# Compressed probabilities turned for four heads at once, against four padded copies of the compressed values

## The chip, the core and the metric

The kernel runs on one core of a Trainium2 chip. The metric is device time in microseconds (us) of one execution, and the median of several. TensorE does the matrix work in the order of its program; VectorE, ScalarE, GpSimd (POOL) and SyncE (SP, which issues the weight DMAs) have queues of their own, and semaphores tie them together. SBUF is the working memory with 128 partitions; PSUM holds what TensorE writes, in 8 banks of 512 float32 columns per partition.

## What is computed

One layer of a hybrid decoder for 512 prompt tokens and 8 x 8 sample tokens: a combined projection, sparse attention with three branches beside a convolution module, a gated merge and an MLP. The change touches the prompt's compressed branch alone. Each of 8 query heads (2 key/value heads, 4 query heads to each) attends to 31 compressed blocks:

```python
kcmp = compress_blocks(kc, w_pk, b_pk)      # 31 blocks of 32 tokens, stride 16
vcmp = compress_blocks(vc, w_pv, b_pv)
...
s_c = jnp.einsum('bqgrd,bngd->bqgrn', q, kcmp)
p_c = masked_softmax(s_c, (cmp_end[None, :] <= t[:, None])[None, :, None, None, :])
o_c = jnp.einsum('bqgrn,bngd->bqgrd', p_c.astype(vcmp.dtype), vcmp)
...
return (gates[:, :, 0][..., None] * o_c + gates[:, :, 1][..., None] * o_s
        + gates[:, :, 2][..., None] * o_w)
```

All attention work is float32.

## The kernel before

The projection runs in stages `s`, one column tile of 128 weights each. SyncE loads a tile into `raw`, ScalarE casts it to a high part `wh` (L877), VectorE makes the low part `wl` (L1310), and TensorE multiplies in three products (L1760 to L1762). Between them VectorE also does the convolution's taps (L1377), ScalarE sigmoids and products, and some stages have an extra job: in `S_GSEL` VectorE selects the sample gates (L1442 to L1449), in `S_VC` TensorE turns the compressed values (`vcmpT`, 128 rows by 31 blocks) and ScalarE copies the result to `vcp` (31 blocks by 128 rows, L1055).

Then come the attention units, a list `UNITS` of 60: first the sample ones, then the prompt's query blocks q = 3, 2, 1, 0 of 128 tokens, for each head pair the selection and the window branch. A loop over n in each engine's program sets the order. TensorE does, for every second n: scores of pair p (`scores`, L2018 to L2056), some gate matmuls of the weights ahead (`gate`, L1760 to L1762, dealt out by the table `FILL`), the turning of the probabilities of pair p-2 (`turn`, L2070, a transpose for each 128 keys), more gate matmuls, and the values of pair p-3 (`values`). VectorE takes maxima and reciprocals and half of the copies out of PSUM, ScalarE the exponentials and the other half, POOL the scaling.

The compressed branch is worked in beside it, once for each query block, i = 0 to 3 for q = 3 to 0, counted back from that block's first unit `FIRST[q]`: scores of all 8 heads (`cmp_scores`, L1901, n = FIRST-8), softmax on VectorE (`cmp_soft`, `cmp_norm`) and ScalarE, which leaves the probabilities in `sm` (128 tokens, 8 heads, 31 blocks). Then `cmp_turn`: TensorE transposes `sm` head by head, four heads at n = FIRST-3 into bank 7 and the other four at FIRST-1 after VectorE has copied the first four to `pcT` (L1417, at FIRST-2 and FIRST). In `values`, a head's first unit pair (c = 1) starts its accumulation with the compressed values (L2091) and goes on with the window or selection values (L2097):

```python
nc.tensor.matmul(ps[rows, 6, cols[x]], vcp[:, rows],
                 pcT[:, (3 - q) % 2, g * G + r + x, :], start=(x == 0), stop=False)
```

The semaphores of this path are `pc_ok` (probabilities ready), `pct_full` (turned), `pct_ok` (copied), `vc_t` and `vc_ok` (values turned, copied).

Of the kernel before, what the change touches and what calls it, by code (L numbers as in the profile page):

```python
# [18 lines left out]
F32 = mybir.dt.float32  # L19
# [7 lines left out]
P = 128  # L27
# [3 lines left out]
DB, DT = 8, 8  # L31
# [183 lines left out]
def build_layer(nc, x_prompt, x_sample, cache_kv, state_kv_win, state_conv, state_ffn, page_table,  # L215
# [6 lines left out]
    with ctx:  # L222
# [47 lines left out]
        probs3 = at("probs3", [P, 512], F32, J + 2880)  # L270
        probs_at = [probs[:, 0, :], probs[:, 1, :], probs[:, 2, :], probs3[:, :]]
        pT = at("pT", [P, 3, 512], F32, I + 6144)
        pcT = at("pcT", [NCP, 2, HEADS, P], F32, I + 7680)
        sc = at("sc", [P, HEADS, NCP], F32, I + 9728)
        se = at("se", [P, HEADS, NCP], F32, I + 9728 + 256)
        sm = at("sm", [P, HEADS, NCP], F32, I + 9728 + 512)
        ext = at("ext", [P, CT, EXT], F32, J)
        yc = at("yc", [P, CT, NT], F32, J + CT * EXT + 8)

# [71 lines left out]
        gsel4 = small("gsel4", [P, 2, 6, G])  # L351
        gsel = small("gsel", [P, 2, 6])
        kcmp = small("kcmp", [P, KVH * NCP + DB * NCS])
        vcmpT = small("vcmpT", [P, NCP + DB * NCS])
        vcp = small("vcp", [NCP, P])
        vcs = small("vcs", [DB * NCS, P])
        qs = small("qs", [P, 2, P])
        cmax = small("cmax", [P, HEADS])
# [81 lines left out]
        cmp_ok = sem("cmp_ok")  # L440
        vc_t = sem("vc_t")
        vc_ok = sem("vc_ok")
        rsel_ok = sem("rsel_ok")
        gsel_mm = sem("gsel_mm")
        gsel_ok = sem("gsel_ok")
# [422 lines left out]
        def _(act):  # L868
# [39 lines left out]
            def cmp_bias(j):  # L908

                act.wait_ge(cmp_mm, j + 1)  # L910
                bk, c0 = 4, 256
                if j == 0:
                    act.wait_ge(const_ok, 2)
                    for g in range(KVH):
                        rows = slice(g * HD, (g + 1) * HD)
                        nc.scalar.activation(kcmp[rows, g * NCP:(g + 1) * NCP], ps[rows, bk, c0:c0 + NCP],
                                             ACT.Identity, bias=bphi[rows, j:j + 1]).then_inc(cmp_ok, 1)
                    dst = kcmp[:, KVH * NCP:]
                else:
                    nc.scalar.activation(vcmpT[:, 0:NCP], ps[:, bk, c0:c0 + NCP], ACT.Identity, bias=bphi[:, j:j + 1])\  # L920
                        .then_inc(cmp_ok, 1)
                    dst = vcmpT[:, NCP:]
                c0 += SEQ // CS
                nc.scalar.activation(
                    dst.rearrange("p (b n) -> p b n", n=NCS),
                    ps[:, bk, c0:c0 + DB * PAST // CS].rearrange("p (b n) -> p b n", b=DB)[:, :, 0:NCS],
                    ACT.Identity, bias=bphi[:, j:j + 1]).then_inc(cmp_ok, 1)
# [69 lines left out]
            for s in range(S_G0):  # L997


                act.wait_ge(slot_used, s + 1)  # L1000
                if s < S_G0 - 1:
                    hi(s + 2)
                e = s
                if s < S_KV:
                    if s % 2 == 0:
                        act.wait_ge(glu_p, s // 2)
                        act.wait_ge(glu_ok, s // 2)
                        nc.scalar.activation(sg[:, :], pair(e % 2), ACT.Sigmoid).then_inc(sg_ok, 1)
                elif s < S_Q:
                    nc.scalar.copy(kvT[:, KV_SLOT[s - S_KV], :], pair(e % 2)).then_inc(kv_ok, 1)  # L1010
                elif s < S_GATE:
                    nc.scalar.mul(qT[:, s - S_Q, :], pair(e % 2), HD ** -0.5).then_inc(q_ok, 1)
                elif s == S_GATE:
                    nc.scalar.activation(gT[:, :], pair(e % 2, m=24), ACT.Sigmoid).then_inc(gt_ok, 1)
                else:
                    nc.scalar.activation(g1[:, s - S_G1, :], pair(e % 2), ACT.Sigmoid).then_inc(g1_ok, 1)
                if s == S_CMP_K:
                    cmp_halves(0)
                if s == S_Q + 1:
                    cmp_halves(1)  # L1020
                if s == S_Q + 2:
                    cmp_bias(1)
                if s < S_KV:
                    past(2 * s)
                    past(2 * s + 1)
                if s == S_CMP_K + 1:
                    act.wait_ge(bphi_in, 64)
                    cmp_bias(0)
                if S_CMP_K < s < S_G0 - 1:
                    n = S_G0 - 2 - S_CMP_K  # L1030
                    conv_products(CW * (s - S_CMP_K - 1) // n, CW * min(s - S_CMP_K, n) // n)
                if s == S_CST:
                    state_rows_out()
                if s >= S_TOK and s < S_GATE:
                    kv_rows(s - S_TOK)
                    if s > S_TOK:
                        kv_rows_out(s - S_TOK - 1)
                if s == S_GATE - 1:
                    kv_rows(TT - 1)
                    kv_rows_out(TT - 2)  # L1040
                if s == S_GATE:

                    act.wait_ge(q_ok, G)
                    nc.scalar.copy(qs[:, :, :].rearrange("p h (b r t) -> p (h b) r t", r=G, t=DT),
                                   qT[:, :, SEQ:NT].rearrange("p r (b t) -> p b r t", t=DT)).then_inc(qs_ok, 1)
                if s == S_GTOK:

                    act.wait_ge(mid_t, 1)
                    nc.scalar.copy(gtok[:, 0:4, :], ps[:, 5, 0:96].rearrange("p (i c) -> p i c", c=24))\
                        .then_inc(gtok_ok, 1)  # L1050
                    nc.scalar.copy(gtok[0:NS, 4, :], ps[0:NS, 5, 96:120]).then_inc(gtok_ok, 1)
                if s == S_VC:

                    act.wait_ge(vc_t, 1)
                    nc.scalar.copy(vcp[:, :], ps[0:NCP, 6, 256:256 + P]).then_inc(vc_ok, 1)  # L1055
                    nc.scalar.copy(vcs[:, :], ps[0:DB * NCS, 6, 384:384 + P]).then_inc(vc_ok, 1)

            def gate_out(j):
# [247 lines left out]
        def _(dve):  # L1306
# [92 lines left out]
            def cmp_norm(i):  # L1399
                dve.wait_ge(ce_ok, i + 1)  # L1400
                if i >= 1:
# [4 lines left out]
                link(nc.vector.tensor_scalar(csum[:, :], csum[:, :], TINY, None, ALU.max))  # L1406
                link(nc.vector.reciprocal(csum[:, :], csum[:, :]))
                link(nc.vector.tensor_tensor(cgate[:, :], csum[:, :], gtok[:, 3 - i, 0:HEADS], ALU.mult))
                nc.vector.tensor_tensor(sm[:, :, :], se[:, :, :],
                                        cgate[:, :].unsqueeze(2).broadcast_to([P, HEADS, NCP]),  # L1410
                                        ALU.mult).then_inc(pc_ok, 1)

            def cmp_turn(i, hf):
                dve.wait_ge(pct_full, 2 * i + hf + 1)
                if i >= 2:
                    dve.wait_ge(pv_done, LAST[3 - (i - 2)] + 1)
                nc.vector.tensor_copy(pcT[:, i % 2, 4 * hf:4 * hf + 4, :].rearrange("p h t -> p (h t)"),  # L1417
                                      ps[0:NCP, 7, :]).then_inc(pct_ok, 1)

            for s in range(S_G0):  # L1420
                if s < S_G0 - 1:
# [17 lines left out]
                if s == S_GSEL:  # L1439

                    dve.wait_ge(gsel_mm, 1)
                    nc.vector.tensor_copy(rsel[:, :], ps[:, 5, 256:256 + G]).then_inc(rsel_ok, 1)  # L1442
                    dve.wait_ge(rsel_ok, 1)
                    for hf in range(2):
# [5 lines left out]
                                            gsel4[:, :, :, :].rearrange("p h c r -> p (h c) r"), AX.X, ALU.add)\  # L1450
                        .then_inc(gsel_ok, 1)
            dve.wait_ge(cst_out, 16 * (1 + DB))
            dve.wait_ge(gtok_ok, 2)
            for n in range(NU + 7):
                if n < NU:
# [28 lines left out]
                for i in range(4):  # L1484
# [2 lines left out]
                    if n == FIRST[3 - i] - 5:  # L1487
                        cmp_norm(i)
                    if n == FIRST[3 - i] - 2:
                        cmp_turn(i, 0)  # L1490
                    if n == FIRST[3 - i]:
                        cmp_turn(i, 1)
                for h in range(2):
                    cols = slice(h * HALF, (h + 1) * HALF)
                    c = n - LN_XC[h]
# [260 lines left out]
        def _(pe):  # L1756
# [150 lines left out]
            for s in range(S_G0):  # L1907
# [68 lines left out]
                if s == S_VC:  # L1976

                    pe.wait_ge(cmp_ok, 5)
                    nc.tensor.transpose(ps[0:NCP, 6, 256:256 + P], vcmpT[:, 0:NCP], ident[:, :])
                    nc.tensor.transpose(ps[0:DB * NCS, 6, 384:384 + P], vcmpT[:, NCP:], ident[:, :]).then_inc(vc_t, 1)  # L1980

            def gate(x0, x1):

# [10 lines left out]
                    if k == KT - 1:  # L1994
                        mm.then_inc(slot_used if h else g0_full, 1)

            def cmp_turn(i, hf):

                if hf == 0:
                    pe.wait_ge(pc_ok, i + 1)  # L2000
                else:
                    pe.wait_ge(pct_ok, 2 * i + 1)
                for h in range(4):
                    mm = nc.tensor.transpose(ps[0:NCP, 7, h * P:(h + 1) * P], sm[:, 4 * hf + h, :], ident[:, :])
                mm.then_inc(pct_full, 1)

            def scores(p):

# [66 lines left out]
            def values(p):  # L2075
# [8 lines left out]
                if q < 4:  # L2084
                    nr = heads_of(2 * p)
                    cols = [slice((r + x) * P, (r + x + 1) * P) for x in range(nr)]
                    if c == 1:
                        pe.wait_ge(pct_ok, 2 * (3 - q) + 2)
                        for x in range(nr):
                            for g, (rows, _, _) in enumerate(heads):  # L2090
                                nc.tensor.matmul(ps[rows, 6, cols[x]], vcp[:, rows],  # L2091
                                                 pcT[:, (3 - q) % 2, g * G + r + x, :], start=(x == 0), stop=False)
                    for x in range(nr):
                        for j in range(q + 1):
                            for rows, pt, v0 in heads:
# [20 lines left out]
                                     start=False, stop=(c == 2)).then_inc(pv_done, 1)  # L2116

            pe.wait_ge(g1_ok, KT - 1)
            pe.wait_ge(vc_ok, 2)
            pe.wait_ge(qs_ok, 1)  # L2120
            pe.wait_ge(val_in, 32 * NPG)
            gate(*fill_at(0, 0))
# [2 lines left out]
            for n in range(NU + 6):  # L2125
# [14 lines left out]
                for i in range(4):  # L2140
                    if n == FIRST[3 - i] - 8:
                        cmp_scores(i)
                    if n == FIRST[3 - i] - 3:
                        cmp_turn(i, 0)
                    if n == FIRST[3 - i] - 1:
                        cmp_turn(i, 1)


                for h in range(2):
# [215 lines left out]
```

## Time and profile before

| what | us |
|---|---|
| median of 3 runs (lowest, highest) | 930.14 (929.21, 930.69) |
| the profiled execution | 929.37 |
| its span, first to last instruction | 927.7 |
| TensorE busy, share | 905.4, 98% |
| VectorE busy, share | 568.2, 61% |
| ScalarE busy, share | 405.3, 44% |
| POOL busy, share | 227.1, 24% |

Busy TensorE includes the overlap of pipelined matmuls. The chain that ended last is on TensorE for 84% of the span and on VectorE for 7%. The profile writes a matmul's form as rows*columns of the weights, so 31*64 is a weight tile of 31 contraction rows and 64 columns; a float32 matmul that is no transpose appears as two records.

### The profile page before, as it was taken

To read this page: it belongs to the slowest core of one execution; us is meant where nothing else is said; L and a number is where in the kernel's file an instruction comes from. 1 tells how busy PE (TensorE), PEld (TensorE's weight loads), DVE (VectorE), ACT (ScalarE), POOL (GpSimd) and SP (SyncE) were. 2 spreads that over 40 slices of the span, in tenths; PEclk is the share of its full clock that TensorE was granted. 3 is DMA by queue.
4 is the path that set the end of the run, shared out by engine and by line. 5 is a ranking of instruction groups with operands and counts; after the bars stand their busy time and mean duration, and the time that the engine had idled before them with its cause. 6 is when DMAs were issued, how large, how long until landed. Compare 5 with 4: busy or idle time off the path is not lost.

```text
span 927.7 us, 17627 instructions
## 1 busy us (share of the span) xinstructions
PE 905.4 (98%) x6692; PEld 839.5 (90%) x6692; DVE 568.2 (61%) x1024; ACT 405.3 (44%) x763; POOL 227.1 (24%) x287
## 2 busy tenths in 40 slices
PE   8889999998999999999999999999999999999996
PEld 7889999997888888899889999999999998888885
DVE  6257698998566664578286676676766765123225
ACT  6423263645454545532265455554455544223112
POOL 5863253464433543132000111101111011000000
PEclk9999999999999999999999999999999999999999
DMA  9676543322200001352702322322223223222222
GB/s 270 155 200 210 115 92 85 103 69 70 55 24 1 24 24 47 110 152 76 177 13 70 90 71 87 90 72 86 79 79 90 82 76 102 80 86 91 89 70 102
DMA packets 111760, 85.10 MB, mean 92 GB/s; under 512 B 13586, under 2 KB 98458, under 8 KB 111640
## 3 DMA queue, kind: packets, MB, share of 16 engines
q1 hardware_dynamic: 105317, 66.83, 25.5%
q0 software_dynamic: 4624, 15.19, 6.0%
q10 hardware_dynamic: 1765, 2.32, 0.8%
q8 instruction: 38, 0.62, 0.3%
q14 instruction: 16, 0.13, 0.0%
HBM read 79.24 MB, written 7.18 MB: 93 GB/s over the span
## 4 chain that ended last, share of the span: by engine, by line
PE 84%; DVE 7%; POOL 3%; issue 2%; ACT 1%; DMA 1%; POOLq 0%; DVEq 0%; ACTq 0%
PE ps L1760 23%; PE ps L1762 22%; PE ps L1761 22%; DVE yc L1377 4%; PE ps L2097 2%; PE ps L2070 2%; DVE wl L1310 2%; PE ps L2030 1%; PE ps L2208 1%; PE ps L2210 1%; PE ps L1847 1%; PE ps L2018 1%; PE ps L2091 1%; DMA ptab<-in_page_table_dram 1%; ACT wh L877 1%
## 5 line engine op out<-in xcount | busy, mean ns | idle before, releaser
L1760 PE MATMUL ps<-z,wh 128*128 128x288 f32 x704 | 208.6, 296 | 0.5 <-DVE z L1641 0.5
L1761 PE MATMUL ps<-z,wh 128*128 128x288 f32 x704 | 207.7, 295 | 0.0
L1762 PE MATMUL ps<-z,wl 128*128 128x288 f32 x704 | 207.0, 294 | 0.0
L1310 DVE TENSOR_TENSOR wl<-raw,wh 128x1024 fp32r<-128x1024 f32 x66 | 87.6, 1328 | 155.2 <-ACT wh L877 155.2
L1760 PE MATMUL ps<-zh,wh 128*128 128x288 f32 (+1 forms) x560 | 172.7, 308 | 3.2 <-ACT g L1071 1.8
L877 ACT CAST wh<-raw 128x1024 fp32r<-128x1024 f32 x66 | 68.5, 1039 | 229.1 <-PE ps L1762 125.2
L1762 PE MATMUL ps<-zh,wl 128*128 128x288 f32 (+1 forms) x560 | 165.2, 295 | 0.0
L1761 PE MATMUL ps<-zl,wh 128*128 128x288 f32 (+1 forms) x560 | 165.2, 295 | 0.0
L1762 PEld LDWEIGHTS ps<-z,wl 128*128 128x128 f32 x704 | 132.6, 188 | 0.0
L1760 PEld LDWEIGHTS ps<-z,wh 128*128 128x128 f32 x704 | 131.9, 187 | 0.6 <-issue 0.6
L1761 PEld LDWEIGHTS ps<-z,wh 128*128 128x128 f32 x704 | 132.2, 188 | 0.0
L1377 DVE SCALAR_TENSOR_TENSOR yc<-ext,par,yc 128x512 f32<-128x512 f32 (+1 forms) x180 | 115.0, 706 | 0.0
L1760 PEld LDWEIGHTS ps<-zh,wh 128*128 128x128 f32 (+1 forms) x560 | 104.1, 186 | 6.2 <-ACT g L1071 2.3
L1761 PEld LDWEIGHTS ps<-zl,wh 128*128 128x128 f32 (+1 forms) x560 | 104.3, 186 | 0.5
L1762 PEld LDWEIGHTS ps<-zh,wl 128*128 128x128 f32 (+1 forms) x560 | 104.0, 186 | 0.5
L1262 ACT CAST wh<-raw 128x1024 fp32r<-128x1024 f32 x44 | 46.2, 1049 | 132.4 <-PE ps L1762 132.4
L847 POOL TENSOR_TENSOR hs<-cv 128x512 f32<-128x512 f32 x22 | 28.4, 1290 | 292.0 <-DVE cv L1713 292.0
L1713 DVE SCALAR_TENSOR_TENSOR cv<-u,par,cv 128x592 f32<-128x592 f32 x88 | 73.5, 835 | 12.8 <-DVE cv L1709 0.2
L1690 DVE TENSOR_TENSOR wl<-raw,wh 128x1024 fp32r<-128x1024 f32 x44 | 53.8, 1223 | 32.0 <-ACT wh L1262 32.0
L1084 ACT ACTIVATE probs<-ps,nmax 128x512 f32<-128x512 f32 (+5 forms) x76 | 38.9, 517 | 71.5 <-PE ps L2070 59.2
L795 POOL TENSOR_TENSOR yc<-yc,cprod 128x576 f32<-128x576 f32 x30 | 54.1, 1805 | 65.0 <-ACT cprod L977 62.8
L1760 PE MATMUL ps<-wh,hp 128*128 128x512 f32 x176 | 69.1, 392 | 0.0
(313 smaller groups left out, 1624.7 us busy)
## 6 DMA issues: line engine op xcount, KB each, us to landing
raw<-in_w_up_dram SPq DMA_DIRECT2D x44, 512.0 KB, 3.8
raw<-in_w_in_dram SPq DMA_DIRECT2D x30, 512.0 KB, 4.0
raw<-in_w_down_dram SPq DMA_DIRECT2D x22, 512.0 KB, 3.6
raw<-in_w_out_dram SPq DMA_DIRECT2D x8, 512.0 KB, 3.6
page<-in_cache_kv_dram POOLq DMA_DIRECT2D x16, 192.0 KB, 2.8
x<-in_x_prompt_dram SPq DMA_DIRECT2D x4, 512.0 KB, 6.5
raw<-in_w_in_dram SPq DMA_DIRECT2D x8, 256.0 KB, 3.5
raw<-in_w_attn_out_dram SPq DMA_DIRECT2D x16, 128.0 KB, 3.1
```

What stands on the lines that cost most here:

```text
L795: nc.gpsimd.tensor_tensor(yc[:, CT - 1, :], yc[:, CT - 1, :], cprod[:, l % 3, :], ALU.add)\
L847: nc.gpsimd.tensor_tensor(hs[:, 0:SEQ], cv[:, 0, 0:SEQ], cv[:, 1, 0:SEQ], ALU.mult)\
L877: nc.scalar.copy(wh[:, s % 2, 0:n], raw[:, s % 2, 0:n]).then_inc(hi_done, 1)
L1084: nc.scalar.activation(probs_at[n % 4][:, j * k:(j + 1) * k], ps[:, n % 3, j * k:(j + 1) * k], ACT.Exp, bias=stats(nmax, n)[:, j:j + 1], a ...
L1262: nc.scalar.copy(wh[:, b, :], raw[:, b, :]).then_inc(hi_done, 1)
L1310: nc.vector.tensor_tensor(wl[:, s % 2, 0:n], raw[:, s % 2, 0:n], wh[:, s % 2, 0:n].bitcast(F32), ALU.subtract).then_inc(lo_done, 1)
L1377: nc.vector.scalar_tensor_tensor(dst, src, w, dst, ALU.mult, ALU.add)\
L1690: nc.vector.tensor_tensor(wl[:, b, :], raw[:, b, :], wh[:, b, :].bitcast(F32), ALU.subtract)\
L1713: nc.vector.scalar_tensor_tensor(cv[:, j, :], u[:, j, l:l + CEXT], par[:, bass.ds(t + P_FW + l * 2 * FT, 1)], cv[:, j, :], ALU.mult, ALU.a ...
L1760: nc.tensor.matmul(out, ah, bh, start=start, stop=False)
L1761: nc.tensor.matmul(out, ah, bl, start=False, stop=False)
L1762: return nc.tensor.matmul(out, al, bh, start=False, stop=stop)
```

## The change

The 31 blocks of a head are padded to 32, so that four heads fill 128 columns. One transpose turns the four heads of a key/value head at once; `pcT` then holds, for one key/value head, 4 x 32 blocks in 128 partitions. The compressed values are made in four copies (`vc4`, one ScalarE activation with a broadcast input), turned at once, and copied to four planes of `vcp`; plane r has the values in partitions 32r to 32r+30 and zeros elsewhere, so that a product over all 128 partitions picks head r. VectorE clears `vcp` in `S_GSEL` and the pad column of `sm` at the end of the stages.

```diff
-        pcT = at("pcT", [NCP, 2, HEADS, P], F32, I + 7680)
+        pcT = at("pcT", [P, 2, KVH, P], F32, I + 7680)
+        vc4 = at("vc4", [P, 4, 32], F32, I + 7680 + 512)
+        vcp = at("vcp", [P, G, P], F32, I + 7680 + 1024)
...
-        sm = at("sm", [P, HEADS, NCP], F32, I + 9728 + 512)
+        sm = at("sm", [P, HEADS, 32], F32, I + 9728 + 512)
...
-                    nc.scalar.activation(vcmpT[:, 0:NCP], ps[:, bk, c0:c0 + NCP], ACT.Identity, bias=bphi[:, j:j + 1])\
-                        .then_inc(cmp_ok, 1)
-                    dst = vcmpT[:, NCP:]
+                    nc.scalar.activation(vc4[:, :, :],
+                                         ps[:, bk, c0:c0 + 32].unsqueeze(1).broadcast_to([P, 4, 32]), ACT.Identity,
+                                         bias=bphi[:, j:j + 1]).then_inc(cmp_ok, 1)
+                    dst = vcmpT[:, :]
...
-                    nc.scalar.copy(vcp[:, :], ps[0:NCP, 6, 256:256 + P]).then_inc(vc_ok, 1)
+                    act.wait_ge(vc_zero, 1)
+                    for r in range(G):
+                        keys = slice(32 * r, 32 * r + NCP)
+                        nc.scalar.copy(vcp[keys, r, :], ps[keys, 6, 256:256 + P]).then_inc(vc_ok, 1)
...
-                nc.vector.tensor_tensor(sm[:, :, :], se[:, :, :],
+                nc.vector.tensor_tensor(sm[:, :, 0:NCP], se[:, :, :],
...
-            def cmp_turn(i, hf):
-                dve.wait_ge(pct_full, 2 * i + hf + 1)
+            def cmp_turn(i):
+                dve.wait_ge(pct_full, 2 * i + 2)
...
-                nc.vector.tensor_copy(pcT[:, i % 2, 4 * hf:4 * hf + 4, :].rearrange("p h t -> p (h t)"),
-                                      ps[0:NCP, 7, :]).then_inc(pct_ok, 1)
+                nc.vector.tensor_copy(pcT[:, i % 2, :, :].rearrange("p g t -> p (g t)"), ps[:, 7, 0:KVH * P])\
+                    .then_inc(pct_ok, 2)
...
                     dve.wait_ge(gsel_mm, 1)
+                    nc.vector.memset(vcp[:, :, :], 0.0).then_inc(vc_zero, 1)
...
             dve.wait_ge(cst_out, 16 * (1 + DB))
+            nc.vector.memset(sm[:, :, NCP:32], 0.0)
...
-                        cmp_turn(i, 0)
-                    if n == FIRST[3 - i]:
-                        cmp_turn(i, 1)
+                        cmp_turn(i)
...
-                    nc.tensor.transpose(ps[0:NCP, 6, 256:256 + P], vcmpT[:, 0:NCP], ident[:, :])
-                    nc.tensor.transpose(ps[0:DB * NCS, 6, 384:384 + P], vcmpT[:, NCP:], ident[:, :]).then_inc(vc_t, 1)
+                    nc.tensor.transpose(ps[:, 6, 256:256 + P], vc4[:, :, :].rearrange("p h n -> p (h n)"), ident[:, :])
+                    nc.tensor.transpose(ps[0:DB * NCS, 6, 384:384 + P], vcmpT[:, :], ident[:, :]).then_inc(vc_t, 1)
...
-            def cmp_turn(i, hf):
-
-                if hf == 0:
-                    pe.wait_ge(pc_ok, i + 1)
-                else:
-                    pe.wait_ge(pct_ok, 2 * i + 1)
-                for h in range(4):
-                    mm = nc.tensor.transpose(ps[0:NCP, 7, h * P:(h + 1) * P], sm[:, 4 * hf + h, :], ident[:, :])
-                mm.then_inc(pct_full, 1)
+            def cmp_turn(i):
+
+                pe.wait_ge(pc_ok, i + 1)
+                for g in range(KVH):
+                    mm = nc.tensor.transpose(ps[:, 7, g * P:(g + 1) * P],
+                                             sm[:, 4 * g:4 * g + 4, :].rearrange("p h n -> p (h n)"), ident[:, :])
+                mm.then_inc(pct_full, 2)
...
-                                nc.tensor.matmul(ps[rows, 6, cols[x]], vcp[:, rows],
-                                                 pcT[:, (3 - q) % 2, g * G + r + x, :], start=(x == 0), stop=False)
+                                nc.tensor.matmul(ps[rows, 6, cols[x]], vcp[:, r + x, rows], pcT[:, (3 - q) % 2, g, :],
+                                                 start=(x == 0), stop=False)
...
-            pe.wait_ge(vc_ok, 2)
+            pe.wait_ge(vc_ok, G + 1)
...
-                        cmp_turn(i, 0)
-                    if n == FIRST[3 - i] - 1:
-                        cmp_turn(i, 1)
+                        cmp_turn(i)
```

Two places where instructions move. First, TensorE at n = FIRST-1 of the first prompt block, before (L2111 and L2115 are the sample values, L2030 to L2036 the next scores; the shapes are those of the output, and a wait is named by its semaphore):

```order
L2111 MATMUL ps<-pT,vwin 64x32 x15
L2115 MATMUL ps<-pT,ktok 64x128 x2
L2004 MATMUL ps<-ident,sm 31x128 [waits pct_ok]
L2004 MATMUL ps<-ident,sm 31x128 x3
L2030 MATMUL ps<-kvT,qT 128x384 [waits exp_ok]
```

And the same place now, where the lines have moved by four to six:

```order
L2115 MATMUL ps<-pT,vwin 64x32 x15
L2119 MATMUL ps<-pT,ktok 64x128 x2
L2034 MATMUL ps<-kvT,qT 128x384 [waits exp_ok]
L2034 MATMUL ps<-kvT,qT 128x384
L2037 MATMUL ps<-kvT,qT 128x128 x2
```

The second group of transposes and its wait are gone; the group at n = FIRST-3 keeps its place, with two instructions of 128x128 for four of 31x128.

Second, VectorE in stage `S_GSEL`, before, behind the stage's last convolution tap:

```order
L1377 SCALAR_TENSOR_TENSOR yc<-ext,par,yc 128x64 [waits conv_c2]
L1442 COPY rsel<-ps 128x4 [waits gsel_mm]
L1445 TENSOR_TENSOR gsel_146<-ps,rsel 128x24 [waits rsel_ok]
L1445 TENSOR_TENSOR gsel_146<-ps,rsel 128x24
L1449 TENSOR_REDUCE gsel<-gsel_146 128x12 [waits rsel_ok]
L1310 TENSOR_TENSOR wl<-raw,wh 128x1024 [waits hi_done]
```

And now:

```order
L1383 SCALAR_TENSOR_TENSOR yc<-ext,par,yc 128x64 [waits conv_c2]
L1448 MEMSET vcp 128x512 [waits gsel_mm]
L1449 COPY rsel<-ps 128x4
L1452 TENSOR_TENSOR gsel_148<-ps,rsel 128x24 [waits rsel_ok]
L1452 TENSOR_TENSOR gsel_148<-ps,rsel 128x24
L1456 TENSOR_REDUCE gsel<-gsel_148 128x12 [waits rsel_ok]
L1316 TENSOR_TENSOR wl<-raw,wh 128x1024 [waits hi_done]
```

The clear of `vcp` stands ahead of the gate selection and of the next weight split.

## Rows read from the trace of the kernel before

**Rows 1.** Busy time by stretch: us, then PE, PEld, DVE, ACT, POOL; clock.

```profile
223.30:233.00 9.70, 7.85 (x86) 6.16 (x87) 4.55 (x13) 4.41 (x12) 2.11 (x4) 0.99 0.34 82
233.00:380.00 147.00, 146.96 (x1466) 124.04 (x1465) 88.58 (x219) 72.08 (x220) 57.49 (x78) 0.99 0.11 30
```

**Rows 2.** Chain that ended last, 160 to 226 us: start, us, what.

```profile
170.89 1.23 DVE wl L1310
...
206.23 1.90 DVE wl L1310
...
222.03 1.15 DVE wl L1310
...
223.31 0.37 PE ps L1760
```

**Rows 3.** Waits of TensorE, 150 to 400 us: total, times, longest.

```profile
PE ps L1760 <- DVE cl L1535: 2.0, 1, 2.0
PE ps L1760 <- ACT g L1071: 1.8, 1, 1.8
PE ps L1760 <- DVE wl L1310: 1.3, 2, 1.0
```

**Rows 4.** The chain, 264 to 283 us.

```profile
266.61 1.02 PE ps L2097 x16
...
269.37 0.87 PE ps L2070 x8
...
270.64 1.02 PE ps L2097 x16
271.66 1.03 PE ps L1901 x8
```

**Rows 5.** The chain, 205 to 400 us.

```profile
245.03 0.55 PE ps L2004 x4
...
341.85 0.58 PE ps L2091 x8
...
343.45 0.55 PE ps L2004 x4
...
373.69 0.59 PE ps L2097 x8
...
375.26 0.44 PE ps L2070 x4
```

**Rows 6.** Weight loads in order of time (idle, releaser); L2091's idle in all.

```profile
266.17 0.19 PEld L2091 LDWEIGHTS ps<-pcT,vcp 31*64 31x64 f32 x4 [0.17 <-issue]
266.53 0.85 PEld L2097 LDWEIGHTS ps<-pT,ktok 128*64 128x64 f32 x16 [0.17 <-issue]
...
269.08 0.93 PEld L2070 LDWEIGHTS ps<-ident,probs 128*128 128x128 f32 x8
...
  issue: 1.9, 12
```

**Rows 7.** VectorE's clears: ns min/median/max, start, form.

```profile
L1316 DVE MEMSET ext<- x1: 158/158/158, 1.3 to 1.3; 128x120 f32 x1
...
L1315 DVE MEMSET bphi<- x1: 59/59/59, 1.3 to 1.3; 128x1 f32 x1
```

**Rows 8.** Instructions of ScalarE and VectorE in order of time, idle before.

```profile
212.65 0.24 ACT L1055 COPY vcp<-ps 31x128 f32<-31x128 f32 x1
...
216.01 1.05 ACT L877 CAST wh<-raw 128x1024 fp32r<-128x1024 f32 x1 [2.96 <-PE ps L1762]
...
225.10 0.47 DVE L1457 TENSOR_REDUCE nmax<-ps 128x1 f32<-128x120 f32 x2 [1.08 <-PE ps L2044]
```

**Rows 9.** The chain, 223 to 240 us.

```profile
232.56 0.13 PE ps L1762
...
233.01 0.24 PE ps L1762
...
235.12 1.40 PE ps L1901 x8
```

More of the change, by code:

```diff
@@ L353, in build_layer @@
         kcmp = small("kcmp", [P, KVH * NCP + DB * NCS])
-        vcmpT = small("vcmpT", [P, NCP + DB * NCS])
-        vcp = small("vcp", [NCP, P])
+        vcmpT = small("vcmpT", [P, DB * NCS])
         vcs = small("vcs", [DB * NCS, P])
@@ L442, in build_layer @@
         vc_ok = sem("vc_ok")
+        vc_zero = sem("vc_zero")
         rsel_ok = sem("rsel_ok")
```

## The prediction

> **What bounds the kernel now.** I read the table of busy time by stretch first. In the stretch from 233 to 380 us, the attention units, TensorE is busy for 146.96 of 147.00 us while VectorE has 88.58 and ScalarE 72.08 [rows 1]. Busy alone could hide waits, so I read the chain of waits next: from 233 to 380 us it holds hardly anything but TensorE pieces, one behind the other, and the list of TensorE's waits between 150 and 400 us has three lines, whose places are 223, 232, 388 and 397 us; none lies between 233 and 380 [rows 3]. So in the units each 0.1 us taken out of TensorE's queue comes out of the time. Ahead of them it is another engine: from 170.89 us the chain runs through VectorE alone (convolution taps and weight splits, no gap), until the split that ends at 223.2 us lets TensorE begin the units at 223.31 [rows 2]; TensorE had then been idle for 1.0 us [rows 3]. The change touches both stretches: it takes work from TensorE in the units and puts an instruction into VectorE's chain ahead of them.
>
> **Part 1, the turns of the compressed probabilities.** Before, each of four blocks is turned in two groups of four transposes. A group is a piece of 0.55 us on the chain; there are eight, the first at 245.03 and the last at 343.45 us [rows 5]: 8 x 0.55 = 4.40 us. After, a block has one group of two transposes of 128 columns. The transposes of the window and selection probabilities (L2070) have that form: eight take 0.87 us [rows 4], four 0.44 [rows 5], so one more costs 0.1075. Four of the old ones are then 0.43, and the 0.12 that is left is what entering the group costs. For a group whose weights have 128 columns the entrance is larger: L1901 takes 1.03 for eight [rows 4], and 1.03 - 8 x 0.1075 = 0.17. New group: 2 x 0.1075 + 0.17 = 0.385 us, four of them 1.54. Gain 4.40 - 1.54 = **2.86 us**. Bounds: with the old entrance of 0.12 the gain is 3.06; if the wider group cost as much as the old one of four, 0.55, it is 2.20. I take 2.86 because L1901 loads weights of the same width at the same kind of place, between values and scores.
>
> The wait that stood ahead of the second group (for VectorE's copy of the first) goes with it; it cost nothing, since no TensorE wait is listed there. The copy to pcT is now one of 256 columns by 128 partitions instead of two of 512 by 31; that is VectorE time under TensorE's cover (88.58 busy of 147), so it counts 0 either way. The copy comes two units before the last one came, so nobody who waits for pct_ok waits longer.
>
> **Part 2, the values.** The multiplication with the compressed values keeps its count: 12 groups (4, 4, 2 and 2 in the four blocks), 64 half-matmuls of 128 moving columns; only the contraction grows from 31 rows to 128. Rows do not set the cost: eight of L2091 with 31 rows take 0.58 us and eight of L2097 with 128 rows take 0.59 [rows 5]. What goes is an entrance. L2097 x16 takes 1.02 both behind L2091 and behind the gate matmuls [rows 4]; with 0.59 for eight, the step is 0.054 and the entrance 0.16. The weight-load row shows the same thing as idle time, 0.17 us "issue" ahead of L2091 and again ahead of L2097, while L2070, which has the 128*128 form of the gate matmuls ahead of it, enters with no idle [rows 6]. L2091 has form 31*64, L2097 form 128*64; after the change both are 128*64. So the entrance of L2097 should go in all 12 places [rows 6]: 12 x 0.16 = **1.92 us**. Bounds: 0 if each group drains for another reason (its semaphores, say), 2.04 with 0.17. I take 1.92 since the one case of the trace in which form stays over a change of line, gate to L2070, shows none.
>
> A rule of the skill bears on this. The Trainium skill, TensorEngine Tiling (Array Packing), Key Properties, says that a change of tiling mode drains the engine, a change of tile within a mode does not. By that rule the 31-row groups sit in a mode of their own and the whole 1.92 us goes; if the drain belonged to the group, the sum would lose this term.
>
> **Part 3, the zeros.** VectorE now clears vcp, 512 columns, ahead of the gate selection, shortly before the weight split of 206.23 us and in the middle of its unbroken chain: nothing hides it. The trace has two clears: 120 columns in 158 ns, 1 column in 59 [rows 7]. That is 0.83 ns a column, so 59 + 511 x 0.83 = **0.48 us** lost. Bounds: below, the 0.16 of the 120-column row; above, the stretch itself: the weight split at 206.23 us takes 1.90 us, the one at 222.03 takes 1.15 [rows 2], so something there can slow VectorE by 1.65, and 0.48 x 1.65 = 0.80. The second clear (8 columns of sm) stands at the end of the stage, where VectorE idles 1.08 us before the first maximum [rows 8]: 0. The wait for the state rows' DMAs only moves ahead of that clear; what is queued behind it, the first maximum, waited for it before.
>
> **Part 4, ScalarE and the small rest.** Three more copies of 31 x 128 stand behind S_VC's transposes, 0.24 us each; ScalarE idles 2.96 us behind them before the next weight cast [rows 8], so 0.72 us is hidden; without that cover it would delay a cast by as much. The compressed values are written in four copies by one activation, 128 columns where it had 31; ScalarE waits for TensorE again behind it in its stage: 0. The one wait that is new, ScalarE for vc_zero, (at 212.65 us) is for a clear that ends near 206: long over. TensorE's wait for five copies instead of two is over ten microseconds before the units. The wider transpose of the compressed values falls in the stretch that VectorE sets: 0.
>
> **The sum.** -2.86 - 1.92 + 0.48 = -4.30 us. The profiled execution is 929.37 us, so 925.07 in its own terms; it lies 0.77 below the median of 930.14 (runs from 929.21 to 930.69). Against the median I predict 930.14 - 4.30 = **925.8 us**. Behind the units the chain passes from TensorE's last gate to the weight cast, the swish and the convolution's split, each released by the one before; that chain moves forward as a whole, so I see nothing that gives the gain back.
>
> **The rivals.** (a) The entrances stay, because a drain belongs to the group and not to the form: -2.86 + 0.48 = -2.4, 927.8 us. For it: every group of L2097 has the idle, whatever stands ahead. Against: L2070 has none. Chance 0.10.
> (b) The change doesn't do what it says: two wide transposes cost as much as four narrow ones and a drain, and the gain of part 1 shrinks to 4 x 0.55 = 2.2 while the entrances stay: -2.2 + 0.48 = -1.7, 928.4 us. Only the L1901 row, which is no transpose, speaks on the new entrance. Chance 0.05.
> (c) TensorE, once ahead, waits in the units for maximum, exponent and scaling, and the gain is given back whole: +0.5, 930.6 us. Against: VectorE and ScalarE are busy for 60% and 49% of the stretch, and no wait on them is seen. Chance 0.07.
> (d) Somewhere a short spell at the lower clock is added: behind the idle 1.8 us at 230 to 232 the chain shows a gate step of 0.24 us for 0.13, from 233.01 on, and L1901 at 1.40 against 1.03 [rows 4, 9], the 1.2 GHz level for the 2.4. That spell cost about half of 2.1 us and 0.37: 1.4. One more gives -2.9, 927.2 us. Chance 0.05.
> (e) Slower: the idle of 1.0 us at 223.3 grows to 1.5 by the clear, and the clock falls there and stays low up to 233, a stretch with two waits already. TensorE's 7.85 us of work [rows 1] would take up to as much again: -4.3 + 7.85 = +3.55, 933.7 us. It decides from the point at which more than 4.3 of the 7.85 us runs at half rate. Against: the idle of 1.0 us was followed by full rate, and the fall came after the longer one. Chance 0.03. The Trainium skill, TensorE: Matmul & The Clock Gate, Part 1, says that idle time returns the array to the lower clock; this trace shows it once in the units, at 233 us.
>
> **How the numbers follow.** The forecast has 0.70, with its own range 925.0 to 926.7. Cases (a), (d) give 927 to 928, (b) 928.4. The range of 924.4 to 928.2 takes in the low end (3.06 + 2.04 - 0.16 = 4.9 off, from the lowest run of 929.21) and (a) and (d); (b) at its edge, (c) and (e) are left out, 0.15 to 0.2. A measurement of this kernel can tell 0.2%, 1.9 us, from no change. Faster by more: forecast 0.70, (d) 0.05, (a) for the most part 0.07: 0.82. Same: the rest of (a), (b), (c): 0.15. Slower: 0.03.
>
> **What would show it.** Right: four pieces of about 0.39 us for the turns on the chain, no idle ahead of the L2097 groups that follow the compressed values, a clear of 0.4 to 0.6 us on VectorE near 205.6 us, the units' start near 223.8 and their end near 375.5 instead of 379.8. Wrong: an idle that stays between the two value groups (a), turns of 0.55 (b), waits of TensorE on ScalarE or VectorE between 233 and 376 (c), steps of 0.24 at new places (d, e).

## The result, and the profile after

The changed kernel takes 923.88 us (median of 6 runs, 921.87 to 924.61), the kernel before, timed between them, 930.41 (6 runs, 928.32 to 932.34). The ratio is 0.9925, with an interval from 0.9905 to 0.9945: faster by 0.75%, 6.5 us where 4.3 were forecast. The direction was right; the time lies 0.5 us below the low end of the range. The profiled execution took 922.10 us, its span 920.5.

**The units.** Waits of TensorE in the kernel after, 150 to 400 us (total, times, longest), which answer [rows 3]:

```profile
PE ps L1766 <- DVE cl L1541: 2.1, 1, 2.1
PE ps L1766 <- ACT g L1077: 1.8, 1, 1.8
PE ps L1766 <- DVE wl L1316: 1.3, 2, 1.0
```

The same three waits, their sizes equal to 0.1 us, and none between 233 us and the end of the units. Busy time by stretch, in the columns of [rows 1]:

```profile
223.30:233.00 9.70, 7.33 (x83) 5.67 (x84) 5.12 (x15) 4.94 (x13) 2.00 (x4) 1.00 0.28 67
233.00:375.50 142.50, 142.46 (x1454) 122.52 (x1453) 85.66 (x215) 72.73 (x221) 57.33 (x79) 1.00 0.12 32
```

TensorE still has no gap to speak of, so work taken from it came out of the time. The chain shows that work (start, us, what), against [rows 4, 5]:

```profile
243.95 0.37 PE ps L2007 x2
...
264.44 0.37 PE ps L2095 x4
264.81 0.87 PE ps L2101 x16
...
268.69 1.02 PE ps L2101 x16
...
279.02 0.37 PE ps L2007 x2
...
310.79 0.37 PE ps L2007 x2
...
331.34 0.37 PE ps L2007 x2
```

L2007 is the turn: four pieces of 0.37 us where there were eight of 0.55. L2095 is the multiplication with the compressed values, L2101 the one with the other values (L2097 before). Behind L2095 sixteen halves of L2101 take 0.87 us; where none stands ahead they still take 1.02. The difference, 0.15, is the entrance that goes. The idle time ahead of L2101 (L2097 before) and its number of places, by what ended it, say the same; first the kernel before, then the one after:

```profile
  issue: 3.7, 22
  DVE pT L1470: 0.2, 1
```

```profile
  issue: 1.5, 9
  DVE pT L1478: 0.3, 2
```

From 23 places to 11: the twelve that were forecast, 2.1 us less idle in all (one more place is put down to VectorE's copy, pT, instead of "issue"). L2095 itself kept its twelve entrances.

**The clear.** The chain of the kernel after in the stretch of [rows 2]:

```profile
201.55 4.61 DVE yc L1383 x8
206.16 0.05 issue
206.21 0.48 DVE vcp L1448
...
207.06 0.20 DVE gsel L1456
207.26 1.41 DVE wl L1316
...
222.56 1.15 DVE wl L1316
223.71 0.14 issue
223.85 0.37 PE ps L1766
```

The clear takes 0.48 us, as priced, and stands in VectorE's chain. But the weight split behind it takes 1.41 instead of 1.90 [rows 2]: 0.49 less. GpSimd (POOL) explains it. It has two adds for the convolution here, one behind the other; the first of them in order of time, of the kernel before and of the one after:

```profile
205.62 1.43 POOL L795 TENSOR_TENSOR yc<-yc,cprod 128x576 f32<-128x576 f32 x1 [3.33 <-ACT cprod L977]
```

```profile
206.16 1.43 POOL L797 TENSOR_TENSOR yc<-yc,cprod 128x576 f32<-128x576 f32 x1 [3.33 <-ACT cprod L980]
```

The adds begin when the last tap ends. Before, the split ends at 206.23 + 1.90 = 208.13 [rows 2], 2.51 us behind the start of the adds; after, at 208.67, again 2.51. That is 1.08 us behind the end of the first add in both, about what a split takes where it is not held up (1.15): in these two traces it gets going when the first add is done, not when it is issued. The units' first gate follows 17.69 us behind the start of the adds in both (223.31 - 205.62 and 223.85 - 206.16). So the clear filled time in which the split would have waited. The Trainium skill, SBUF — State Buffer, section "SBUF: two separate sides", says that a VectorE instruction with two inputs in SBUF and a GpSimd instruction that reads SBUF exclude each other for the whole instruction, and under "Who interferes with whom" that one with at most one such input, outside the modes that use two ports, does not contend. Split and clear are one of each, and the trace agrees: the split ends 1.08 us behind the add, the clear takes its 0.48 beside it.

**The clock.** The rest of the gain is none of the three terms. Windows in the columns of [rows 1], the clock being the third number from the end; first the kernel before, then the one after:

```profile
232.00:238.00 6.00, 5.97 (x36) 5.78 (x37) 1.99 (x8) 1.28 (x5) 2.58 (x3) 0.72 0.40 105
386.00:396.00 10.00, 7.95 (x49) 7.75 (x48) 5.10 (x7) 3.69 (x5) 4.72 (x7) 0.83 0.66 232
```

```profile
232.00:238.00 6.00, 5.47 (x46) 5.29 (x47) 2.77 (x11) 2.25 (x11) 3.51 (x5) 1.00 0.43 111
386.00:396.00 10.00, 9.72 (x74) 9.49 (x73) 8.19 (x14) 3.48 (x4) 3.84 (x3) 1.00 1.07 286
```

In the kernel before, TensorE drops for a short spell to the 1.2 GHz level at 233 us and again at 390; in this execution of the kernel after it does neither, although the waits of 1.8 and 2.05 us are still there.

### The profile page after: what moved, and what is told of

The parts are those of the page before. It is cut to its first block, busy times and chain, and to the rows that moved or that the text cites. A ratio compares the mean times of both kernels' runs of the same rounds, so it can differ in the third digit from the quotient of the medians.

```text
span 920.5 us, 17581 instructions
## 1 busy us (share of the span) xinstructions
PE 898.7 (98%) x6668; PEld 835.7 (91%) x6668; DVE 564.3 (61%) x1022; ACT 405.3 (44%) x766; POOL 226.6 (25%) x287
## 4 chain that ended last, share of the span: by engine, by line
PE 84%; DVE 7%; POOL 3%; issue 2%; DMA 1%; ACT 1%; POOLq 0%; DVEq 0%; ACTq 0%
PE ps L1766 23%; PE ps L1768 22%; PE ps L1767 22%; DVE yc L1383 5%; PE ps L2074 2%; PE ps L2101 2%; DVE wl L1316 2%; PE ps L2034 1%; PE ps L2210 1%; PE ps L2212 1%; PE ps L1853 1%; PE ps L2022 1%; DMA ptab<-in_page_table_dram 1%; DMA page<-in_state_kv_win_dram 1%; PE ps L2095 1%
## 5 line engine op out<-in xcount | busy, mean ns | idle before, releaser
L1766 PE MATMUL ps<-wh,hp 128*128 128x512 f32 x176 | 69.1, 392 | 0.0
L1768 PE MATMUL ps<-wh,hp 128*128 128x512 f32 x176 | 68.6, 390 | 0.0
```

The costliest lines, as they stand in the source:

```text
L1766: nc.tensor.matmul(out, ah, bh, start=start, stop=False)
L1768: return nc.tensor.matmul(out, al, bh, start=False, stop=stop)
```

## The experiments

The theory: the work taken from TensorE is 2.86 + 1.92 us as forecast, the clear costs nothing because it lies in a wait for GpSimd, and what is left of the gain is clock. The rivals: the work is worth more than its terms; the clear costs its 0.48 us and something else pays for it; the clock follows the work and has no part of its own.

Two measures are used for all of them. **The units' length** goes from the first gate behind the wait at 223 us to the gate behind the wait for L1541 (cl; L1535 before), both rows of TensorE in order of time. **Time at full clock** sums the runs: each lists its time and its mean granted clock, and time x (1 - clock) is the time lost to the half rate, as far as TensorE works through it. L1541 splits the convolution's output; its wait is the first behind the units. A job is a batch of runs in which the kernel before is timed as well.

**Both kernels again.** No edit.

> The kernel before, unchanged, timed against itself. Theory W (the change takes 4.3 to 4.8 us of TensorE work off the path, and the rest of the measured 6.5 us is half-rate spells of TensorE's clock that the kernel before has more often): ratio 1.000; the runs spread over 3 to 4 us, and a run's time falls with its mean granted clock, about 1.3 us for each 0.0025; at a clock of 0.995 about 929.4. Theory S (all 6.5 us is work that I mis-sized): the runs of equal clock lie 6 us or more above those of the changed kernel.

> The changed kernel once more, on the same chip. W: ratio 0.993 to 0.995; at equal granted clock 4.3 to 4.8 us under the kernel before, the rest of the difference a higher mean clock. S: 6 us or more under it at equal clock.

Measured: the kernel before against itself 929.60 and 929.66 us (12 and 23 runs), ratio 1.0002 [0.9988, 1.0016]; the kernel after 923.98 (6 runs), 0.9933 [0.9914, 0.9953]. The first gate and the end of the units, of the kernel before and of the one after in this job:

```profile
224.32 0.37 PE L1760 MATMUL ps<-zh,wh 128*128 128x288 f32 x1 [1.05 <-DVE wl L1310]
...
389.39 0.37 PE L1760 MATMUL ps<-ch,wh 128*128 128x288 f32 x1 [2.05 <-DVE cl L1535]
```

```profile
223.68 0.37 PE L1766 MATMUL ps<-zh,wh 128*128 128x288 f32 x1 [1.01 <-DVE wl L1316]
...
384.05 0.37 PE L1766 MATMUL ps<-ch,wh 128*128 128x288 f32 x1 [2.05 <-DVE cl L1541]
```

165.07 us before, 160.37 after: 4.70 less. Both executions have the spell at 233 us, so this is work alone, against 4.78 forecast (2.86 + 1.92). In the first pair the lengths are 165.08 and 158.80 (223.85 to 382.65): 6.28 less, because that execution of the kernel after has no spell at 233. One spell is therefore 1.57 us here (160.37 - 158.80).

**The old contraction for eight of the twelve value groups** (rows31). The two blocks with four groups each multiply a head over its own 31 rows again; the output stays the same.

```
-  nc.tensor.matmul(ps[rows, 6, cols[x]], vcp[:, r + x, rows], pcT[:, (3 - q) % 2, g, :],
-                   start=(x == 0), stop=False)
+  keys = slice(32 * r, 32 * r + NCP) if q >= 2 else slice(0, P)
+  nc.tensor.matmul(ps[rows, 6, cols[x]], vcp[keys, r + x, rows],
+                   pcT[keys, (3 - q) % 2, g, :], start=(x == 0), stop=False)
```

> The changed kernel, but the compressed values of the blocks q = 3 and 2 are multiplied over the 31 partitions of the head alone (form 31*64 as before), eight of the twelve groups; the transposes, the clears and all else as changed. If the saved entrance is one of form: 8 x 0.155 = 1.2 us slower than the changed kernel at equal clock, and the idle ahead of the eight L2101 groups is back, 0.17 us each. If the entrance belongs to something else: equal to the changed kernel.

Measured: 926.17 us (12 runs), ratio 0.9964 [0.9952, 0.9977]. L2102 (the values) idles ahead of its groups for

```profile
  issue: 2.8, 17
```

instead of 1.5 us in 9 places: eight more, one for each group put back. The units run from 224.54 to 386.07 us, 161.53, spell at 233 included: 1.16 more than the 160.37 above, 0.145 for each of the eight entrances. So the entrance belongs to the change of form, not to the group, and 31 rows for 128 make no other difference that these lengths show. All twelve groups in the old form weren't tried.

**The clear on GpSimd** (poolclear). It stands ahead of the add that begins when the taps end.

```
+  if l == 25:
+      pool.wait_ge(cmp_y, 2)
+      nc.gpsimd.memset(vcp[:, :, :], 0.0).then_inc(vc_zero, 1)
...
-  nc.vector.memset(vcp[:, :, :], 0.0).then_inc(vc_zero, 1)
```

> The changed kernel with the clear of the values' planes on POOL between two convolution adds instead of on VectorE. If VectorE's unbroken chain sets the start of the units: the units start 0.5 us earlier, 0.5 us faster at equal clock. If the clear's cost was already given back by less contention in the weight split behind it (1.41 us in place of 1.90): 0 to 0.1 us.

Measured: 924.03 us (6 runs), 0.9937 [0.9921, 0.9954]: no gain. GpSimd in order of time, then the chain:

```profile
206.54 0.52 POOL L799 MEMSET vcp<- 128x512 f32 x1 [3.31 <-ACT cprod L983]
207.02 3.79 POOL L800 TENSOR_TENSOR yc<-yc,cprod 128x576 f32<-128x576 f32 x2
```

```profile
206.97 0.20 DVE gsel L1458
207.17 2.36 DVE wl L1319
```

The split ends at 209.53, once more 2.51 us behind the start of the adds, and takes 2.36 us to do so. The units' first gate comes at 224.69, 18.13 us behind the last tap (206.56), where it was 17.69 in the kernel after (206.16 to 223.85). Neither case of the expectation has that: taken off VectorE and put ahead of GpSimd's adds, the clear costs about its 0.5 us, too little for the medians to show. The adds are what this place waits for.

**Three clears, and the clear one stage earlier** (clear3, clear_early; one run each). Three clears stand behind each other on VectorE at the same place, each waiting for the one ahead; or the one clear stands at the end of the stage before.

```
...
+  for r in range(3):
+      if r:
+          dve.wait_ge(vc_zero, r)
+      nc.vector.memset(vcp[:, :, :], 0.0).then_inc(vc_zero, 1)
```

```
+  if s == S_GSEL - 1:
+      dve.wait_ge(cmp_y, 2)
+      nc.vector.memset(vcp[:, :, :], 0.0).then_inc(vc_zero, 1)
```

> The changed kernel with the clear of the values' planes done three times in the same place. Read in the trace, not in the time: if the clear costs its own time, the weight split behind it ends 0.96 us later than with one clear; if it lies beside POOL's add, for which the split waits anyway (it took 1.90 us without the clear, 1.41 behind one, 1.13 elsewhere), the split takes its bare 1.13 us and ends about 0.7 us later, the first clear and a part of the second being covered.

> The changed kernel with the one clear a stage earlier on VectorE, behind the taps, where no gate selection leaves POOL an opening. Read in the trace: the split in the stage of the gate selection takes 1.90 us again, and the units start 0.48 us later against the start of the stages than with the clear in its place (223.68 against a first split at 62.54 us); if the clear's place has no part in it, the start is the same.

Measured: 926.86 and 923.74 us. A single time has a spell or two of clock in it, so the traces are read. The chain with three clears:

```profile
200.16 1.14 DVE wl L1316
...
205.95 0.50 DVE vcp L1451
...
208.12 0.20 DVE gsel L1459
208.32 1.65 DVE wl L1316
```

From the split at 200.16 us to the units' first gate at 223.97 it is 23.81 us; with one clear (200.26 to 223.68) 23.42. Two more clears, 1.31 us of VectorE's time with their waits, cost 0.39. So the first one is free and about 0.9 of the next 1.3 us too. The expectation missed how: the split did not take its bare 1.13 us but 1.65, for it now met GpSimd's second add, and ended (209.97) 1.08 us behind that one:

```profile
207.46 1.43 POOL L797 TENSOR_TENSOR yc<-yc,cprod 128x576 f32<-128x576 f32 x1
```

What gave the time back is the tap behind the split, which the second add had held up (1.91 us after one clear, 0.74 after three). With the clear moved out of the stage, VectorE in order of time has

```profile
200.08 0.48 DVE L1447 MEMSET vcp<- 128x512 f32 x1
200.49 1.16 DVE L1316 TENSOR_TENSOR wl<-raw,wh 128x1024 fp32r<-128x1024 f32 x1
...
207.96 2.03 DVE L1316 TENSOR_TENSOR wl<-raw,wh 128x1024 fp32r<-128x1024 f32 x1
```

and the first gate at 223.98. From the start of the split at 200.49 that is 23.49; with the clear inside the stage the same list gives 223.68 - 200.19 = 23.49. Without the clear the split at 207.96 simply takes its 2.0 us again. These two traces differ in more than the clear, since here one add got in among the taps (at 205.77; the eight taps take 5.86 us for 4.68); but the kernel before, in the second job, gives 224.32 - 200.82 = 23.50. In its new place the clear does cost: against the kernel after in the second job this execution was 0.24 us early from 62 us on and is 0.30 late at 200.49, 0.54 in all.

**Work put back into TensorE's queue** (after_pad): 22 multiplications of 128 columns that nothing uses, one in each of 22 units.

```
+  if 6 <= p < 28:
+      busy(4, 1)
```

> The changed kernel with 22 dummy float32 matmuls in the units (one ahead of the turn of each unit pair 6 to 27, 0.214 us each, 4.7 us in all), so that what comes behind the units stands again as far from 233 us as before the change. If TensorE sets the pace of the units, 4.7 us more; if the missing spell at 390 us hangs on that distance, it comes back, and the time is that of the kernel before, 929 to 930. If the changed kernel has the higher clock for another reason: 928 to 928.7 and no spell at 390.

Measured: 929.96 us (12 runs), 0.9999 [0.9986, 1.0013], the kernel before again. The units run from 224.06 to 389.25, 165.19 us, and the spell is back at 390:

```profile
386.00:396.00 10.00, 7.95 (x49) 7.75 (x48) 5.06 (x8) 4.20 (x5) 4.19 (x7) 0.83 0.62 226
```

So putting 4.8 us of work back brings the clock's part back, too, and the third rival holds this far: the wait for L1541 is followed by a spell in the profiles with units of 165 us, and not in those with shorter ones. Why, these runs don't say; the wait is 2.05 us long either way.

**The idle places filled** (before_fill, after_fill): unused multiplications ahead of the gates that wait at 223, 232 and 388 us, 4, 8 and 9 of them, in the kernel before and in the kernel after.

```
...
+  busy(4, 4)
   gate(*fill_at(0, 0))
...
+  if p == 2:
+      busy(4, 8)
...
+  busy(7, 9)
   pe.wait_ge(c_step, 2 * CT)
```

> The kernel before with dummy float32 matmuls (identity by identity, 128 columns, into a PSUM bank that is free there) in three idle places of TensorE: 4 ahead of the first gate matmuls of the units (idle 1.0 us), 8 ahead of the gate matmuls that wait for g0's first copy (1.8 us), 9 ahead of the convolution's output (2.0 us). Theory C (the part of the gain that is not work is TensorE's clock: before has half-rate spells behind these idle places, the changed kernel fewer): the steps of 0.24 us at 233 and 390 us go, 2.5 to 3 us faster than before, 927, granted clock 0.997. If idle places have no part in it: 929.7 or slower, clock as before.

> The changed kernel with the same dummy matmuls at the same three places. C: the spell at 233 us goes; clock 0.997; 1 to 1.5 us under the changed kernel, 922.5; and with the clock out of the comparison it lies 4.5 to 4.9 us under the kernel before with the dummies, the work that was taken away. If the whole 6 us were work: 6 us under it.

Measured: 927.06 us for the kernel before (12 runs), 0.9975 [0.9963, 0.9988], both spells gone; 923.27 for the kernel after (6 runs), 0.9927 [0.9909, 0.9946]. The clock is thus worth 2.3 us to the kernel before, and with the idle filled in both the change is worth 3.8 instead of 6.5, where the expectation had 4.5 to 4.9. The units, in which neither filled profile has a spell, last 163.45 us (223.97 to 387.42) and 158.75 (223.96 to 382.71): 4.70 by work once more. The chain of the filled kernel after shows where the missing 0.9 can have gone:

```profile
489.41 0.87 PE ps L2276 x8
490.28 2.97 PE ps L2319 x44
493.26 0.54 PE ps L1766
493.80 0.24 PE ps L1767
...
496.19 0.20 PE ps L1768
496.39 0.13 PE ps L1766
```

Behind 44 transposes of 16 columns the gate steps take 0.24 us: a new spell, at a place where the filled kernel before has none (clock 1.00 from 490 to 501 us).

**Those 44 transposes cut in two** (fill_split), on top of after_fill: 22 ahead of the wait for the last half of z, 22 behind the tile that follows.

```
-  for t in range(2 * FT):
...
+  turn_sf(0, FT)
   pe.wait_ge(z2_ok, 7)
   tile(0, S_UP % 2, 0, KT, z2, halves=(1,)).then_inc(slot_used, 1)
+  turn_sf(FT, 2 * FT).then_inc(sf_t, 1)
```

> The changed kernel with the dummies at the three idle places, and the 44 small transposes of the FFN history (2.97 us with no wait, ahead of a spell of half rate at 493 us) cut into two groups of 22 with a half tile of projection between them. If the run of small transposes is what the clock falls behind: no spell at 493 to 500, the clock 0.997 or above in most runs, about 922.3 us median; two more entrances cost 0.3. If not: 923.3 as without the cut.

Measured: 925.32 us (6 runs), 0.9948 [0.9929, 0.9968]. The profile has no spell at 493 us, and the kernel is 2 us slower. (One profile doesn't show that the cut took the spell away: the first one of the kernel after has none there either.) TensorE's waits from 470 to 530 us:

```profile
PE ps L1766 <- DVE wl L1696: 1.7, 1, 1.7
PE ps L1766 <- DVE z L1647: 1.0, 2, 0.5
```

and VectorE in order of time:

```profile
497.17 0.89 DVE L1688 COPY sfT<-ps 128x704 f32<-128x704 f32 x1 [5.02 <-PE ps L2321]
...
500.83 1.23 DVE L1696 TENSOR_TENSOR wl<-raw,wh 128x1024 fp32r<-128x1024 f32 x1 [2.63 <-ACT wh L1268]
```

The copy of the transposed rows comes at 497.17 instead of 493.30. ScalarE loads its table and casts the weights behind that stage, so the split comes 1.72 later and TensorE waits 1.7 us that it did not wait before. The expectation (922.3 us) missed who waits for the transposes. The waits grew by 2.2 us (0.5 to 2.7); by the table below some 3 us came in, and the rest isn't accounted for.

**All runs together.** Mean over all runs of a kernel, in us; "lost" is the mean of time x (1 - clock).

| kernel | runs | mean | lost | rest |
|---|---|---|---|---|
| before (last three jobs) | 69 | 929.81 | 6.57 | 923.24 |
| after (two jobs) | 12 | 923.53 | 5.08 | 918.45 |
| rows31 | 12 | 926.33 | 6.64 | 919.69 |
| poolclear | 6 | 924.06 | 4.78 | 919.28 |
| after_pad | 12 | 929.78 | 6.51 | 923.27 |
| before_fill | 12 | 927.02 | 3.17 | 923.85 |
| after_fill | 6 | 923.13 | 4.31 | 918.82 |
| fill_split | 6 | 925.40 | 3.39 | 922.01 |

The clock of a run is listed to 0.001, which is 0.9 us, so differences of some tenths say little here. What it shows: between before and after 4.79 us are work and 1.49 are clock. Rows31 gives back 1.24 us of work, after_pad 4.82. The spread of one kernel is clock as well: the changed kernel's 12 runs fall into 922.0 (mean of five at 0.997) and 924.8 (five at 0.992), with one run at 0.994 and one at 0.995; the kernel before has no run at 0.997, and 18 of its 69 at 0.990, at 931.8. Where the spells stood in the profiles from 200 to 900 us:

| spell at | profiles |
|---|---|
| 233, 390 | before (twice), after_pad |
| 233, 496 | after (second job), rows31, poolclear, clear3 |
| 493 or 494 | clear_early, after_fill |
| none | after (first job), before_fill, fill_split |

The spell at 390 us is in every profile whose units were 165 us long and whose idle was left, and in none with 158.8 to 161.9. The one at 233 is in seven of the nine whose idle was left and in none of the three where it was filled. The one at 493 to 497 takes its place in six of the eight profiles with the changed units, but not in all. That is why the clock's part is a mean of 1.5 us and not a fixed gain.

## Why the prediction was right and where not

**What bounds the kernel: right.** No new wait of TensorE appeared in the units, the work taken out of its queue came out of the time to within 0.1 us (4.70 of 4.78), and the same amount put back (after_pad) gave the time of the kernel before.

**The turns: right.** 0.385 us each was forecast, 0.37 measured, four of them. Taking the entrance of 128-column weights from L1901 was the right neighbour.

**The entrances of the values: right.** 0.16 in twelve places was forecast; 0.15 on the chain, 0.145 by undoing eight. Rival (a), a drain for every group, falls with rows31. The rule of the Trainium skill, TensorEngine Tiling (Array Packing), Key Properties, that the prediction cited holds here: eight groups back in the old form brought eight entrances back.

**The clear: the term was mis-sized.** The first step that failed is "in the middle of its unbroken chain: nothing hides it". Its 0.48 us was right, its place too, its price was 0 instead of +0.48. The chain was unbroken because a split that waits for GpSimd shows as a busy instruction of 1.90 us and not as idle time. The prediction had that row in hand, beside the 1.15 of the same instruction elsewhere, and read the difference as a factor by which VectorE runs slow, which even raised the bound on the clear. It was a wait, 0.75 us long, and work of another kind fits into it. So the sum for the three terms should have been -4.78. One of the signs named for it came true by luck: the units did start near 223.8 (223.85), but that profile is 0.54 us late from 62 us on (its first split there starts at 62.69, before the change at 62.15), and in the second job the start is at 223.68 against 224.32.

**The clock: left out on one side.** This step put the time outside the range: a spell that goes was put at nothing, without a reason. The sum was made at the clock of the profile shown, and rivals (d) and (e) asked only whether a spell is added. The spell at 233 us stood in [rows 9]; the one at 390 was not looked for. That a kernel with two spells could lose one was no case, so the range ended at the largest gain by work, 4.9 us (off 929.21 that is 924.3, the range says 924.4; the measured 923.88 is below both). Taken over all runs the change lost 1.49 us less to the half rate. Rival (d)'s price of 1.4 us was right (1.57 for the one at 233), its sign was one of two.

With the clear at 0 the forecast would have been 930.14 - 4.78 = 925.4, still 1.5 us above the measured 923.88; that rest is the clock by the sums over all runs, though what makes a spell come or go stays open. Rivals (b) and (c) fall by the 0.37 us pieces and the list of waits, (e) by the granted clock of 1.00 from 223.3 to 233 us after.

**The small rest: right.** The second clear, the added copies and the wait for vc_zero appear in no wait of TensorE and on no chain.

## What to carry to other kernels

When the same instruction takes 1.2 us in one place and 1.9 in another, look at what GpSimd does at that moment: the excess may be a wait, and work that does not meet GpSimd can fit into it. When a bound engine loses or gains a few microseconds of work, its idle places move against each other, and its half-rate spells can come and go with them: list every spell of the profile before, price each (here 1.5 us), and put the loss and the gain of one into the range. To compare two such kernels, take each run's time less its time lost to the clock, or the length of a stretch that has the same spells in both traces.

## What the runs showed of the hardware

A switch of the stationary tile from 31 x 64 to 128 x 64 costs TensorE 0.145 to 0.16 us each time, while the 31 or 128 rows cost the same once in the form (eight halves of L2091 took 0.58 us with 31 rows, eight of L2095 0.59 with 128).

A VectorE clear runs beside a GpSimd add (0.48 us there), a VectorE instruction with two sources in SBUF does not: the split ended 1.08 us behind the end of the add that it met, whether it began 0.15, 0.6 or 1.1 us behind the start of the first add (2.51 us from that start to its end) or met the second one (clear3).

An idle of 2.05 us at the same instruction was followed by a half-rate spell in the three profiles with 165 us of units ahead of it and in none of the six with 159 to 162. And 44 transposes of 16 columns, 2.8 to 3.0 us with no wait among them, were followed by a spell in six of eleven profiles; cut in two, they were not in the one profile taken, which is too few to say that the cut did it.
